# Behind both output projections of a two-layer trunk: direct weight words ahead of the last T words, two direct products ahead of the norm's spread, the reciprocal behind unit 2's words

### What does this kernel compute?

```python
h = h + jnp.concatenate([main, mem_out], axis=-1) @ w_out[l]
h = h + 0.5 * swiglu(rmsnorm(h, ffn2_norm[l]), ffn2_w_gate_up[l], ffn2_w_down[l])

def rmsnorm(x, gain):
    y = x32 * lax.rsqrt(jnp.mean(x32 * x32, axis=-1, keepdims=True) + EPS)
    return (y * gain).astype(x.dtype)

def swiglu(x, w_gate_up, w_down):
    gate, up = jnp.split(x @ w_gate_up, 2, axis=-1)
    return (jax.nn.silu(gate) * up) @ w_down
```

### Which lines change?

On both seams, in the program of each engine:

- **PE:** unit 1's product B21 moves ahead of the spread, so that B11 and B21 stand before it and T4 behind it.
- **ACT:** the rounding of unit 1's direct words (`whole_lead`) moves ahead of the high T words of the last pair. `take_first` and the rounding of unit 2's direct words move ahead of the root and of `take_whole`.
- **DVE:** the cuts of unit 1's direct words, the last `add_square` and `second_sum` move ahead of the low T words. Behind `last_sums(1)`, the cut of unit 2's direct words and `second_sum` come ahead of the reciprocal; `first_sums(2)` comes ahead of `partial_sums(1, 1)`.
- **POOL:** `third_sum` of unit 2 waits for DVE's `second_sum` of that unit too.

The core of the diff:

```diff
@@ seven_unit, PE
                 if spread:
+                    seven_product(to[2], direct_at(u, 2), operands("B21"))
                     spread_sum(fed_by[name], bank=bank_of(g) + 5)
                     pe.wait_ge(t_ready, PAIRS * (x + 1))
-                seven_product(to[4], direct_at(u, 1), operands("T4"))
-                seven_product(to[2], direct_at(u, 2), operands("B21")).then_inc(product_done, 1)
+                    seven_product(to[4], direct_at(u, 1), operands("T4")).then_inc(product_done, 1)
+                else:
+                    seven_product(to[4], direct_at(u, 1), operands("T4"))
+                    seven_product(to[2], direct_at(u, 2), operands("B21")).then_inc(product_done, 1)
@@ ACT
+            def whole_lead(name):
+
+                u, done = first_unit[name], DONE * units_before(name)
+                act.wait_ge(raw_in[slot(u + 1)], weights_landed(u + 1))
+                act.wait_ge(product_done, done + 1)
+                direct_round(u, 1, slice(0, PAIRS - 1)).then_inc(direct_hi, 2)
+                act.wait_ge(product_done, done + 2)
+                direct_round(u, 1, slice(PAIRS - 1, PAIRS)).then_inc(direct_hi, 1)
...
+                        if n == 0 and normed:
+                            first_sums(1, None)
+                            return
                         if n == 1 and normed:
+                            take_first(1, 1)
+                            next_direct(1)
                             root_mean_square(fed_by[name], rstd[:], bank=bank_of(g) + 5)
                             take_whole()
+                            first_sums(2, at + 4)
+                            return
...
+                        if n == PAIRS - 1:
+                            whole_lead(feeds[name])
                         t_hi(name, n)
@@ feed_pair, DVE
                 add_square(name, 2 * kk)
+                if kk == PAIRS - 1:
+                    fed = feeds[name]
+                    u = first_unit[fed]
+                    dve.wait_ge(direct_hi, sums_made(fed) + 2)
+                    direct_cut(u, 1, slice(0, PAIRS - 1))
+                    dve.wait_ge(direct_hi, sums_made(fed) + 3)
+                    direct_cut(u, 1, slice(PAIRS - 1, PAIRS)).then_inc(direct_lo, 2)
+                    add_square(name, KT - 1)
+                    second_sum(fed, u, 1, by=3)
                 t_lo()
@@ step, DVE
                         if n == 1 and normed:
+                            next_direct(1)
+                            second_sum(name, u, 2)
                             reciprocal_of_rms(fed_by[name], rstd[:])
+                            first_sums(2)
+                            partial_sums(1, 1)
+                            up_second(1, 1)
+                            return
...
                         if normed:
-                            whole_step()
+                            first_sums(1)
@@ step, POOL
-                        if n == 0 and whole_first(name):
-                            after_second(1)
+                        if n < 2 and whole_first(name):
+                            after_second(n + 1)
                         third_sum(u, n + 1, i)
```

More of the change, by code:

```diff
@@ L1906, in next_direct @@
                             act.wait_ge(product_done, done + 1)
-                            direct_round(u, 1, slice(0, PAIRS - 1)).then_inc(direct_hi, 2 if normed else 1)
+                            direct_round(u, 1, slice(0, PAIRS - 1)).then_inc(direct_hi, 1)
                             act.wait_ge(product_done, done + 2)
@@ L1935, in step @@
                         next_direct(n, i)
-                        if n == 0 and not normed:
+                        if n == 0:
                             take_first(0, 0, closed=3)
                         first_sums(n + 1, at + 4, i)
-                        if n == 1 and not normed:
+                        if n == 1:
                             silu(0, 0)
@@ L2462, in add_square @@
                                         ALU.add).then_inc(sum_ready, 1)
[L2464 to L2474, removed]
             def second_sum(name, u, m, i=0, by=1):
@@ L2490, in direct_cut, with feed_pair @@
                                                direct(w_hi, slot(u))[:, pairs].bitcast(F32), ALU.subtract)
+            def feed_pair(name, kk):
+                t_one, t_two, t_four_three, odd_lo, even_lo, t_lo, late_lo = pair_columns(name, kk)
+                t_one()
+                odd_lo()
+                late_lo()
+                even_lo()
+                t_two()
+                t_four_three()
+                add_square(name, 2 * kk)
+                if kk == PAIRS - 1:
[7 more added lines that the diff above has]
+                    second_sum(fed, u, 1, by=3)
+                t_lo()
             def sum_cut(s, r0, r1, at, signal, by=1):
@@ L2733, in next_direct @@
                             direct_cut(u, n + 1).then_inc(direct_lo, 1)
-                    def whole_step():
-                        dve.wait_ge(direct_hi, sums_made(name) + 2)
-                        direct_cut(u, 1, slice(0, PAIRS - 1))
-                        dve.wait_ge(direct_hi, sums_made(name) + 3)
-                        direct_cut(u, 1, slice(PAIRS - 1, PAIRS)).then_inc(direct_lo, 2)
-                        second_sum(name, u, 1, by=3)
-                        add_square(fed_by[name], KT - 1)
-                        first_sums(1)
                     def step(n, j, i=0, split=None):
```

### What did one profiled run look like?

How to read it: one execution, slowest core, us unless ns; L and a number is a source line. 1 busy time by engine, 2 the same in 40 slices (tenths; PEclk the granted TensorE clock), 3 DMA queues, 4 the chain that set the end, 5 groups by cost and what they waited for, 6 DMA issues and landing times.

```text
span 1907.7 us, 32335 instructions
## 1 busy us (share of the span) xinstructions
PE 1895.9 (99%) x12505; PEld 1692.0 (89%) x12505; DVE 1424.0 (75%) x1649; ACT 836.1 (44%) x1128; POOL 506.9 (27%) x401
## 2 busy tenths in 40 slices
PE   9999999999999999999999999999999999999998
PEld 8889998878877899998888999998887789999887
DVE  6669994378866899998446899996446599999623
ACT  5434452245455544444224444453335464444423
POOL 1224421112914044432010333331011015443100
PEclk9999999999999999999999999999999999999999
DMA  6333333344221233333334433333351133333321
GB/s 201 110 111 96 102 92 98 96 133 135 89 74 41 72 110 110 104 94 98 99 95 149 117 110 98 100 89 114 91 202 45 45 89 108 98 102 98 123 99 66
DMA packets 313985, 195.78 MB, mean 103 GB/s; under 512 B 18543, under 2 KB 304896, under 8 KB 313394
## 3 DMA queue, kind: packets, MB, share of 16 engines
q1 hardware_dynamic: 309872, 181.76, 33.0%
q10 hardware_dynamic: 3138, 9.79, 1.5%
q0 software_dynamic: 896, 3.16, 0.5%
HBM read 188.23 MB, written 6.46 MB: 102 GB/s over the span
## 4 chain that ended last, share of the span: by engine, by line
PE 93%; DVE 5%; ACT 1%; issue 1%; POOL 0%; ACTq 0%; DVEq 0%; POOLq 0%
PE ps L733 29%; PE ps L735 28%; PE ps L734 28%; PE ps L1545 1%; PE ps L1571 1%; DVE w_lo L2380 1%; DVE w_lo L2488 1%; DVE hid_lo L2723 0%; PE ps L960 0%; PE ps L1556 0%; PE ps L982 0%; PE ps L972 0%; DVE rstd L2395 0%; PE ps L1393 0%; PE ps L1271 0%
## 5 line engine op out<-in xcount | busy, mean ns | idle before, releaser
L733 PE MATMUL ps<-x_hi,w_hi 128*128 128x256 f32 (+1 forms) x1774 | 570.2, 321 | 3.1 <-DVE w_lo L2488 1.8
L735 PE MATMUL ps<-x_hi,w_lo 128*128 128x256 f32 (+1 forms) x1774 | 560.5, 316 | 0.0
L734 PE MATMUL ps<-x_lo,w_hi 128*128 128x256 f32 (+1 forms) x1774 | 560.4, 316 | 0.0
L733 PEld LDWEIGHTS ps<-x_hi,w_hi 128*128 128x128 f32 x1774 | 338.5, 191 | 29.1 <-issue 5.5
L735 PEld LDWEIGHTS ps<-x_hi,w_lo 128*128 128x128 f32 x1774 | 338.3, 191 | 21.8
L734 PEld LDWEIGHTS ps<-x_lo,w_hi 128*128 128x128 f32 x1774 | 338.6, 191 | 19.5 <-issue 1.0
L2380 DVE TENSOR_TENSOR w_lo<-raw,w_hi 128x2048 fp32r<-128x2048 f32 (+1 forms) x99 | 213.6, 2158 | 147.2 <-ACT w_hi L1639 147.2
L1639 ACT ACTIVATE w_hi<-raw 128x2048 fp32r<-128x2048 f32 (+2 forms) x100 | 163.9, 1639 | 336.7 <-PE ps L735 336.5
L1709 ACT ACTIVATE w_hi<-sums 128x1024 fp32r<-128x1024 f32 (+1 forms) x153 | 161.3, 1054 | 255.1 <-PE ps L735 126.1
L733 PE MATMUL ps<-t_x,w_hi 128*128 128x256 f32 x912 | 259.1, 284 | 0.0
L3472 POOL TENSOR_TENSOR hid<-gate_up 128x512 f32 (+1 forms) x88 | 158.7, 1804 | 375.9 <-DVE sums L2483 212.9
(11 more groups left out here) (397 smaller groups left out, 2919.7 us busy)
## 6 DMA issues: line engine op xcount, KB each, us to landing
raw<-in_ffn_w_gate_up SPq DMA_DIRECT2D x174, 512.0 KB, 5.0
raw<-in_ffn_w_down SPq DMA_DIRECT2D x48, 384.0 KB, 4.0
raw<-in_ffn_w_down SPq DMA_DIRECT2D x48, 320.0 KB, 3.3
raw<-in_gdn_w_in SPq DMA_DIRECT2D x26, 512.0 KB, 4.8
raw<-in_ffn_w_down SPq DMA_DIRECT2D x20, 512.0 KB, 4.3
raw<-in_w_out SPq DMA_DIRECT2D x16, 512.0 KB, 4.5
raw<-in_kv_w SPq DMA_DIRECT2D x12, 512.0 KB, 4.3
raw<-in_mem_w_kv SPq DMA_DIRECT2D x8, 512.0 KB, 4.2
```

Of the source, the lines that this page charges most:

```text
L733: nc.tensor.matmul(dst, hi, xh, start=first, stop=False)
L734: nc.tensor.matmul(dst, hi, xl, start=False, stop=False)
L735: return nc.tensor.matmul(dst, lo, xh, start=False, stop=last)
```

### How fast was the old version?

| | |
|---|---|
| median of 3 runs | 1909.76 us (1908.71 to 1910.01) |
| the profiled execution's own time | 1909.96 us |
| its span in the profile | 1907.7 us |
| PE busy | 1895.9 us, 99% |
| DVE busy | 1424.0 us, 75% |
| ACT busy | 836.1 us, 44% |
| POOL busy | 506.9 us, 27% |
| granted TensorE clock | 0.999 of full speed |

### What was predicted before the run?

DVE's gapless queue, through when it reaches `last_sums(3)`, was taken to bind PE at the seams. +2.1 at the first and -0.35 at the second gave +1.75 on 1909.96, so 1911.7, as median 1911.5 us, range 1908.7 to 1913.0.

### What happened to the run time?

The kernel needs nearly the same time, 0.12% more.

| | before | changed |
|---|---|---|
| median of 22 runs each | 1910.16 us (1908.71 to 1910.70, and one of 6630.87) | 1912.26 us (1911.81 to 1913.66) |
| the profiled execution's own time | 1909.96 us | 1912.41 us |
| its span | 1907.7 us | 1909.9 us |

The ratio is 1.0012 (95% interval 1.0006 to 1.0017): 2.1 us slower, less than the 3.8 us taken for a difference. It was predicted at 1911.5, within 1908.7 to 1913.0. The forecast change was +1.75 and the measured one is +2.10 (1912.26 - 1910.16); the other 0.40 of the distance from 1911.5 is the median of the kernel before, which was 1909.76 over its first 3 runs and 1910.16 over these 22.

What follows compares the result with a forecast made beforehand.

Steps and rivals of the forecast that it cites:

- item 3: DVE behind wout0, reciprocal to `last_sums(2)`: same instructions reordered, one stall beside POOL's sum goes, -0.27 us.
- item 5: Unit 3's B22 behind wout0: no slack, PE late by DVE's +2.26 us, less some 0.15 of merged hesitations.
- Item 1: DVE behind wout0: low T words behind unit 1's direct words lose the cover of an idle time, +0.90 us.
- item 2: DVE behind wout0: cut of unit 2's direct words, now ahead of the reciprocal, waits for ACT; DVE 2.53 us late.
- the rule quoted from the Trainium skill: DVE instructions with two SBUF inputs and GpSimd instructions reading SBUF exclude each other wholly; with one SBUF input, free.
- Item 4: Unit 3's direct words behind wout0: 1.7 us of slack for 2.26 of delay, so PE waits 0.5.
- The dearer bound: Unit 3's direct words behind wout0: POOL's product goes ahead, holds the cut up by 1.15 us; PE waits 1.7.
- The second seam: wout1 to up3: PE's first wait goes, but PE then waits for DVE in units 2 and 3; -0.35 us.
- The moved product: PE's B21 ahead of the spread, at the first seam: costs nothing and wins nothing; 0.2 if the squares were late.
- the waits vanish for good: Rival: PE's waits behind wout1 vanish and stay gone, 2.75 us less, 1907.0; chance 0.13.
- the first seam loses nothing: Rival: behind wout0 DVE's idle time is covered and `t_lo` fits in, leaving only -0.35, 1909.4; chance 0.17.
- the slower one: Rival: POOL's product precedes unit 3's direct-word cut at both seams, delay not given back at `gate_scale`; 1914.1, chance 0.10.

Runs made afterwards that it cites:

- experiment 2: Changed kernel with the reciprocal, the root and the copy of unit 0 back ahead of unit 2's direct words: 1911.06 us, ratio 1.0007.
- experiment 1: Changed kernel with the last pair's low and high T words back ahead of unit 1's direct words: 1913.29 us, ratio 1.0019.
- experiment 3: Changed kernel with POOL's first product held back until DVE has cut unit 3's direct words: 1911.29 us, ratio 1.0006.
- experiment 4: Changed kernel with root and reciprocal made for 256 of 512 tokens at both seams: 1908.90 us, ratio 0.9995.
- experiment 6: Kernel before with only PE's product B21 moved ahead of the spread: 1910.17 us, ratio 1.0001.
- experiment 7: Kernel before; behind wout0 only the last add_square moved, behind wout1 T words late and the root's table fetched early: 1908.04 us, ratio 0.9990.
- experiment 8: Kernel before; behind wout0 only the last add_square moved, behind wout1 T words late, table load left at the root: 1909.60 us, ratio 0.9999.

### Why was the prediction right, and where its terms were off?

The direction, the size and the mechanism held: 1912.26 for 1911.5, and +2.28 by the two seams for +1.75. The 0.53 that the two seams took more than forecast are two terms of the sum that were mis-sized: 0.19 at each seam (item 3) and 0.15 at the first (item 5). By its own steps:

- **Item 1, low T words, +0.90.** The size is right where it can be seen alone: +0.88 in experiment 2. In the change it is contained in item 2, as the prediction said ("item 1 included"), and experiment 1 shows it: undoing it returns nothing at the first seam.
- **Item 2, DVE 2.53 late at the reciprocal.** Held. The forecast was 674.0; measured 673.80, on a seam that began 0.17 earlier. Behind wout1 the forecast 1571.3 is +10.3 from unit 0's end, and +10.18 was measured. The idle time ahead of the cut was forecast at 1.5 and came at 1.53, at the second seam at 1 and came at 1.27.
- **Item 3, the stall of -0.27.** It went: `last_sums(2)` took 1.22 where it took 1.48, since POOL's sum (678.55) now lies beside additions out of PSUM. That is again what the rule quoted from the Trainium skill (SBUF — State Buffer, "Who interferes with whom") says. But 0.19 came in its place, which the sum lacked: the new order puts `up_second` (679.83) right behind the addition of `partial_sums` (679.04), into the same tile, and it starts 0.79 behind it. In the old order a cut stood between the two; where that is still so, one unit on, the cut starts 0.61 behind the same addition (688.12 and 688.73). Net -0.08 a seam in place of -0.27. This step was mis-sized, by 0.19 at each seam. The reason lies in the code: `up_second` waits for the signal of that addition (`gate_step`), the cut does not. POOL, which runs beside the pair, is not the reason: in the changed kernel's trace 70 such additions with a POOL instruction beside them are followed by the cut, and it starts 0.60 to 0.61 behind each. No run tried the pair apart.
- **Item 4, unit 3's direct words.** The dearer bound came true: POOL's product (683.53) went ahead of the cut, which took 2.85, and PE waited 1.64 (forecast 1.7). The cost was to be given back at `gate_scale`, and the row shows that (0.68 where it took 1.79). "Late by the same sum either way" was too simple, and left out that `partial_sums` waits for this product: with the product held back each seam was 0.53 shorter (experiment 3).
- **Item 5, PE late by DVE's lateness, less 0.15.** The first half held to 0.01 (2.46 and 2.46) and again in experiment 4 (1.60 and 1.62). The 0.15 was a mistake: small hesitations ahead of the last wait cannot be saved, because PE's next start is set by DVE, whatever PE did before (in the table of all runs PE ends 14.4 us behind DVE's `last_sums(3)` whatever its waits were). First seam: +2.1 forecast, 2.26 + 0.19 = 2.45 by the mended sum, 2.46 measured.
- **The second seam, -0.35.** -0.18 measured, and -0.35 + 0.19 is -0.16: the same missing term. The wait in unit 1 vanished as foreseen, and units 2 and 3 took the time back.
- **The moved product, nothing either way.** +0.22 and -0.13 alone (experiment 6), +0.2 in the median: nothing that can be measured.
- **The rivals.** That the waits vanish for good is refuted for this order, and experiment 7 shows what it lacked: the reciprocal kept ahead, and its table fetched early. That the first seam loses nothing is refuted by the waits. Of the slower one the first half happened (POOL's product went first at both seams), but the delay was given back at `gate_scale`.

So where did the expected gain go? 2.65 us of PE's waits and slow restarts behind wout1 were removed; DVE was hardly earlier at the sums' cut of unit 3 (+29.93 for +30.11), so PE waits for it. At wout0 the same order cost DVE an idle time, and there was no wait to win.

Open is why the clock fell in experiments 2 and 8. It fell behind waits of PE of 1.96 and 1.92 us. Behind waits of 1.64 and 1.65 (changed kernel and experiment 1), 1.58 (experiment 6) and 0.93 (experiment 7) no profile shows it. The wait of experiment 6 stands ahead of the same unit and ends at nearly the same time (1575.06) as that of experiment 2 (1574.82), so the place alone is not the cause. Each was profiled once; the medians of both kernels agree with the loss, but a wait of 1.9 us placed elsewhere was not tried.

### What carries over to other kernels?

When one engine's queue has no gaps and a second engine waits for it in several places, removing one of the waits only moves it to the next one; count how much earlier the feeding engine reaches the last place at which it is just in time. A long instruction (here the reciprocal, 3.35 us) should stand where the queue would otherwise wait, not behind a wait for another engine. Two seams that run through the same code can need two orders: here an order that suited one cost the other 2.46 us, and splitting them made the kernel 1.9 us (0.1%) faster than before.

### What did the runs show of the hardware?

- **The tensor engine's clock can fall after one wait.** Behind a wait of 1.92 us the granted clock stayed at 1.00 for 1.5 us, then stood at 0.50 (1.2 GHz) until about 1578.7 (experiment 8). Behind the wait of 1.96 us in experiment 2 it stayed at 1.00 for 0.5 us and then stood at 0.50 as long. PE lost about 1.5 us by it, three quarters of the wait itself, and the seam about 1.1. The page's clock of 0.998 or 0.999 of full speed over the span does not show it; a window of 2.5 us does.
- **The table load is short but sits on a path.** A load takes 1.28 us, and the root starts 1.30 after it (1565.11 and 1566.41 in experiment 8). The Trainium skill (ScalarE: Activation LUTs, "What ACT_TABLE_LOAD costs") gives about 1.28 us for the load as well, and a drain of 1.38 us beside it; the trace agrees on the load and shows no such drain. Fetched early it fell into an idle time of ACT (1.59 us in experiment 8, for POOL's sum) and cost nothing. It gave back 1.6 us by the medians and 2.11 by the seam, of which about 1.1 is the clock's.
- **A product of POOL costs DVE once, wherever it falls.** It made a cut of 1.75 take 2.85 (changed kernel), or a `gate_scale` of 0.68 take 1.79. Held back behind the cut (experiment 3) it lengthened neither, but DVE stood idle 1.28 us until it was done.
- **A DVE row that waits for the row just ahead of it starts later.** Behind the second addition of `partial_sums` (128x512, 0.69 us) the cut, which does not wait for it, starts 0.60 to 0.61 us after the addition's start, and `up_second`, which does, 0.79 after it at both seams of the changed kernel. Whether the signal or the shared tile costs this, no run parted.
